# Differential queries projected with features on the partitions, with rope tables scaled by the row norm

### What does this kernel compute?

```python
HEAD_DIM = 64; DIFF_HEADS = 4; PARTIAL_ROPE_DIM = HEAD_DIM // 4      # D_MODEL = 1024

def _rotate(x, cos, sin):
    half = x.shape[-1] // 2
    x1, x2 = x[..., :half], x[..., half:]
    return jnp.concatenate([x1 * cos - x2 * sin, x1 * sin + x2 * cos], axis=-1)

def _partial_rope(x, cos, sin):
    return jnp.concatenate([_rotate(x[..., :PARTIAL_ROPE_DIM], cos, sin), x[..., PARTIAL_ROPE_DIM:]], axis=-1)

    h = _rmsnorm(x, norm_mix_g)
    proj = jnp.einsum('bsd,de->bse', h, w_in)
    dq, dk, dv, gq, gk, gv = jnp.split(proj, SPLITS, axis=-1)
    dq = _partial_rope(dq.reshape(B, S, DIFF_HEADS, 2, DIFF_QK_DIM).transpose(0, 2, 3, 1, 4), cos_p, sin_p)
    dk = _partial_rope(dk.reshape(B, S, DIFF_HEADS, 2, DIFF_QK_DIM).transpose(0, 2, 3, 1, 4), cos_p, sin_p)
    ...
    # per head and per half m: s = q k^T * scale; p = softmax(s); a = p[0] - lam * p[1]; out = a v
    # then: grouped attention, output projection, cross attention on 256 memory tokens,
    #       a convolved gated feed-forward, and a last norm
```

### What does the change do?

The differential queries of a unit are no longer projected tile by tile with tokens on the partitions. The weight tile is the stationary operand and all 208 own tokens are the moving one, so the result has features on the partitions and needs no transpose; half of the contraction is done in slot 0 and half in slot 1 (in unit 0: slots 2 and 3). The rope is then done on VectorE across partitions: the weight columns of queries and keys are put in another order on the host, so that the two halves of a rotated pair lie 32 rows apart, and the keys' rope on GpSimd reads that order. The row norm, before a scale per partition, is multiplied once into the two rope tables: a diagonal of the norms and a matmul with ones spread it over all partitions. The cosine table has ones, and the sine product zeros, in the rows that do not turn. ScalarE and VectorE then split the 208 columns into high and low parts in one step a unit.

```diff
 def unit_tiles(u):
-    if u == 0:
-        return (0, 1, *Q_TILES, *range(2, NK))
-    return (*Q_TILES, *range(NK)) if u <= GQA_UNIT else Q_TILES
+    if u in DIFF_UNITS:
+        return tuple(range(NK))
+    return (*Q_TILES, *range(NK)) if u == GQA_UNIT else Q_TILES
+
+def unit_places(u):
+    return (0, 1, *Q_TILES, *range(2, NK)) if u == 0 else (*Q_TILES, *range(NK))
...
+        if u in DIFF_UNITS and t in Q_TILES:
+            steps.append(("queries", u, t - NK))
+            if u:
+                steps.append(("qk", *unturned.pop(0)))
+                if t == Q_TILES[1]:
+                    steps.append(("query_rope", u))
+            elif t == Q_TILES[1]:
+                steps.append(("query_tables",))
+            return
...
+            if u in DIFF_UNITS and slot == (2 if u else 9):
+                steps += [("query_split", u)] if u else [("query_spread",), ("query_rope", 0), ("query_split", 0)]
...
+                elif kind == "query_tables":
+                    sp.wait_ge(x_split, split_no(Q_TILES[0]) + 1)
+                    sp.wait_ge(squared, X_SUMS["x_sum", Q_TILES[1]] + 1)
+                    sp.dma_start(q_cos[:, :], a["query_cos"]).then_inc(tables_in, 16)
+                    sp.dma_start(q_sin[:, :], a["query_sin"]).then_inc(tables_in, 16)
...
+                elif kind == "query_tables":
+                    ...
+                    nc.gpsimd.memset(q_turned[:, :], 0.0).then_inc(table_step, 1)
+                    pool.wait_ge(rstd_done, X_SUMS["x_sum", Q_TILES[1]] + 1)
+                    for t, (q0, r) in zip(Q_TILES, QT):
+                        nc.gpsimd.tensor_scalar(diag[0:r, q0:q0 + r], ident[0:r, 0:r], rstd[0:r, t:t + 1], 1.0, ALU.mult, ALU.mult).then_inc(query_diag, 1)
...
+            def queries(u, part):
+                if part == 0 and u == 1:
+                    pe.wait_ge(mean_done, X_SUMS["x_sum", NK - 1] + 1)
+                elif part == 0 and u == 2:
+                    pe.wait_ge(mem_row_done, 1)
+                elif part == 0 and u > 2:
+                    pe.wait_ge(finished, u - 2)
+                if u == 0:
+                    pe.wait_ge(x_split, split_no(Q_TILES[0]) + 1)
+                for k in range(part * KT // 2, (part + 1) * KT // 2):
+                    if u and k % 2 == 0:
+                        pe.wait_ge(w_split, u * W_PIECES + k // 2 + 1)
+                    ins = three(queries_bank(u), [((wq_hi[:, k, :], wq_lo[:, k, :]), (xq_hi[:, k, :], xq_lo[:, k, :]))], first=k == 0, last=k == KT - 1)
+                if part:
+                    ins.then_inc(queries_done, 1)
...
+                elif kind == "query_spread":
+                    pe.wait_ge(query_diag, 2)
+                    for q0, r in QT:
+                        ins = nc.tensor.matmul(ps_s[:, BANK + q0:BANK + q0 + r], ones[0:r, :], diag[0:r, q0:q0 + r], start=True, stop=True)
+                    ins.then_inc(query_spread, 1)
...
+                elif kind == "query_split":
+                    act.wait_ge(query_roped, u + 1)
+                    for m in range(2):
+                        rows = slice(m * HD, (m + 1) * HD)
+                        for z in (diff_q, diff_qz):
+                            ins = nc.scalar.mul(z[rows, u % 2, m, :], q_rot[rows, :], QK_SCALE)
+                    ins.then_inc(query_hi, 1)
...
+            def query_rope(u):
+                bank, half, shift = queries_bank(u), HD // 8, HD // 2
+                if u == 0:
+                    ...
+                    for z in (q_cos, q_sin):
+                        nc.vector.tensor_tensor(z[:, :], z[:, :], ps_s[:, BANK:BANK + WIN], ALU.mult).then_inc(table_step, 1)
+                    dve.wait_ge(table_step, 3)
+                dve.wait_ge(queries_done, u + 1)
+                if u:
+                    dve.wait_ge(query_lo, u)
+                    dve.wait_ge(query_roped, u)
+                for row in range(0, P, shift):
+                    src, other = slice(row, row + half), slice(row ^ shift, (row ^ shift) + half)
+                    nc.vector.tensor_tensor(q_turned[other, :], bank[src, :], q_sin[src, :], ALU.mult)
+                nc.vector.tensor_tensor(q_rot[:, :], bank, q_cos[:, :], ALU.mult).then_inc(dve_step, 1)
+                steps += 1
+                dve.wait_ge(dve_step, steps)
+                nc.vector.tensor_tensor(q_rot[:, :], q_rot[:, :], q_turned[:, :], ALU.add).then_inc(query_roped, 1)
...
+                elif kind == "query_split":
+                    dve.wait_ge(query_hi, u + 1)
+                    for m in range(2):
+                        rows, other = slice(m * HD, (m + 1) * HD), slice((1 - m) * HD, (2 - m) * HD)
+                        ins = nc.vector.scalar_tensor_tensor(diff_q[other, u % 2, m, :], q_rot[rows, :], QK_SCALE, f32(diff_q[rows, u % 2, m, :]), ALU.mult, ALU.subtract)
+                    ins.then_inc(query_lo, 1)
...
+    turning = HD // 8
+    one = np.r_[0:turning, 2 * turning:HD // 2 + turning, turning:2 * turning, HD // 2 + turning:HD]
+    heads = np.concatenate([one + h * HD for h in range(2 * P // HD)])
+    units = [np.concatenate([w[:, heads], w[:, 2 * P:]], 1) if u < DIFF_HEADS else w for u, w in enumerate(units)]
```

More of the change, by code:

```diff
@@ L108, in attention_steps @@
     steps += [("x_square", 0), ("x", 1), ("x_square", 1)]
-    order = [*unit_tiles(0), NK + 2, NK + 3]
+    order = [*unit_places(0), NK + 2, NK + 3]
     split = [0, 1, Q_TILES[0], *range(2, NK), NK + 2, NK + 3]
@@ L129, in project @@
         if u == 0:
-            place = unit_tiles(0).index(t)
-            steps.append(("proj_begin", t))
+            place = unit_places(0).index(t)
+            if t < NK:
+                steps.append(("proj_begin", t))
             steps.append(("x_sum", t))
@@ L149, in attention_steps @@
         w_hi, w_lo = w_slots.get(u, ((1, 2, 5, 6), (3, 6, 8, 9)))
-        for slot, t in enumerate(unit_tiles(u)):
+        for slot, t in enumerate(unit_places(u)):
             if u >= 1 and slot in (4, 7):
@@ L311, in build @@
         xq_raw = at("xq_raw", [P, KT, WIN], F32, 205.25)
+        q_cos, q_sin, q_turned, q_rot = (at(n, [P, WIN], F32, 208.5 + 0.8125 * i) for i, n in enumerate(("q_cos", "q_sin", "q_turned", "q_rot")))
         sq, tmp, diag = (at(n, [P, WIN], F32, 211.75 + 0.8125 * i) for i, n in enumerate(("sq", "tmp", "diag")))
@@ L422, in build @@
         dve_step, pool_step = sem("dve_step"), sem("pool_step")
+        queries_done, query_roped, query_hi, query_lo, tables_in, table_step, query_diag, query_spread = (
+            sem(n) for n in ("queries_done", "query_roped", "query_hi", "query_lo", "query_tables_loaded", "query_tables_scaled", "query_diag", "query_rows_spread"))
         lam_sums, lam_exps, lam_done, gains_ready = sem("lambda_sums"), sem("lambda_exps"), sem("lambda_done"), sem("scaled_gains")
@@ L459, in queries_turned, with queries_bank, query_weights_used @@
             return max(last) + 1
+        def queries_bank(u):
+            return ps_m[:, 0:WIN] if u else ps_s[:, 0:WIN]
+        def query_weights_used(engine, u):
+            if u - 1 in DIFF_UNITS:
+                engine.wait_ge(queries_done, u)
+            elif u:
+                engine.wait_ge(proj_done, PROJ["proj", u - 1, Q_TILES[1]] + 1)
         def natural(u, t):
@@ L592, in weight_hi @@
                 pool.wait_ge(loaded, 16 * loads)
-                if u:
-                    pool.wait_ge(proj_done, PROJ["proj", u - 1, Q_TILES[1]] + 1)
+                query_weights_used(pool, u)
                 for j, k in enumerate((2 * i, 2 * i + 1)):
@@ L616, in rope @@
                     pool.wait_ge(roped, n)
+                if u in DIFF_UNITS:
+                    halved = lambda z: z.rearrange("p (h s e) -> p h s e", s=2, e=HD // 2)[:, :, :, 0:half]
+                    x, ra, rb = halved(natural(u, t)[0:r, 0:P]), halved(work[0:r, 0, 0:P]), halved(work[0:r, 1, 0:P])
+                    both = cos[0:r, t, :].rearrange("p (s e) -> p s e", s=2).unsqueeze(1).to_broadcast([r, heads, 2, half])
+                    nc.gpsimd.tensor_tensor(ra, x, both, ALU.mult).then_inc(pool_step, 1)
+                    for side in range(2):
+                        factor = sin[0:r, t, side * half:(side + 1) * half].unsqueeze(1).to_broadcast([r, heads, half])
+                        nc.gpsimd.tensor_tensor(rb[:, :, side, :], x[:, :, 1 - side, :], factor, ALU.mult).then_inc(pool_step, 1)
+                    steps += 3
+                    pool.wait_ge(pool_step, steps)
+                    nc.gpsimd.tensor_tensor(x, ra, rb, ALU.add).then_inc(roped, 1)
+                    return
                 nc.gpsimd.tensor_tensor(ra, x, cos[0:r, t, :].unsqueeze(1).to_broadcast([r, heads, width]), ALU.mult).then_inc(pool_step, 1)
@@ L650, in _ @@
                     rows_rstd(*what)
+                elif kind == "query_tables":
+                    pool.wait_ge(x_split, split_no(Q_TILES[0]) + 1)
+                    pool.wait_ge(squared, X_SUMS["x_sum", Q_TILES[1]] + 1)
```

(54 more changed lines are left out.)

### What did one profiled run look like?

One profiled execution on the slowest core, in us unless ns is written; L12 is line 12 of the kernel. 1 busy time (PEld: TensorE's weight loads), 2 busy tenths in 40 slices (PEclk: granted clock), 3 DMA queues, 4 the chain that ended last, 5 costly groups with the idle time before them and its releaser, 6 DMA issues.

```text
span 635.6 us, 14417 instructions; the slowest of 8 cores (624.2 to 635.6 us)
## 1 busy us (share of the span) xinstructions
PE 571.2 (90%) x4478; PEld 553.8 (87%) x4478; DVE 444.0 (70%) x842; ACT 356.2 (56%) x822; POOL 242.5 (38%) x487
## 2 busy tenths in 40 slices
PE   2787899989989878889999989999999999999994
PEld 1787889979879768879999889999999999999994
DVE  4887666573673673778877676556599999996552
ACT  4573545554546563657666563546476666665550
POOL 3567576575683783273222102420013333230000
PEclk9888889999999996979999997999999999999997
DMA  8445002001020024332343344334366666667631
GB/s 230 154 150 141 27 26 75 27 26 52 26 75 2 26 85 140 101 101 68 100 154 101 100 134 119 132 144 161 98 208 210 198 206 200 193 191 232 201 116 54
DMA packets 25338, 76.01 MB, mean 120 GB/s; under 512 B 3632, under 2 KB 6704, under 8 KB 25136
## 3 DMA queue, kind: packets, MB, share of 16 engines
q1 hardware_dynamic: 25264, 75.09, 38.3%
HBM read 74.24 MB, written 0.84 MB: 118 GB/s over the span
## 4 chain that ended last, share of the span: by engine, by line
PE 48%; DVE 22%; issue 13%; POOL 7%; ACT 7%; DMA 1%; DVEq 1%; ACTq 0%; POOLq 0%; SPq 0%
DVE blk_lo L1494 6%; PE bank L829 6%; PE bank L773 4%; PE bank L774 4%; PE bank L775 4%; PE bank L746 4%; DVE conv L1684 4%; PE bank L748 3%; PE bank L747 3%; PE bank L830 3%; PE turned L889 3%; DVE up L1692 2%; PE ps_o L916 2%; PE ps_s L746 1%; DVE neg_max L1524 1%
## 5 line engine op out<-in xcount | busy, mean ns | idle before, releaser
L1494 DVE TENSOR_TENSOR blk_lo<-blk_raw,blk_hi 128x1024 fp32r<-128x1024 f32 (+1 forms) x104 | 125.4, 1209 | 19.7 <-ACT blk_hi L1166 19.3
L1166 ACT CAST blk_hi<-blk_raw 128x1024 fp32r<-128x1024 f32 (+1 forms) x108 | 110.4, 1025 | 26.4 <-PE bank L830 18.2
L773 PE MATMUL bank<-wkv_hi,xk_hi 128*128 128x256 f32 x320 | 96.3, 301 | 17.0 <-DVE xk_lo L1389 11.9
L774 PE MATMUL bank<-wkv_lo,xk_hi 128*128 128x256 f32 x320 | 93.3, 292 | 0.0
L775 PE MATMUL bank<-wkv_hi,xk_lo 128*128 128x256 f32 x320 | 93.2, 291 | 0.0
L773 PEld LDWEIGHTS bank<-wkv_hi,xk_hi 128*128 128x128 f32 x320 | 64.0, 200 | 19.1 <-issue 18.0
L735 POOL TENSOR_TENSOR gated<-conv 128x206 f32<-128x206 f32 x22 | 33.1, 1504 | 85.7 <-DVE conv L1686 77.3
L774 PEld LDWEIGHTS bank<-wkv_lo,xk_hi 128*128 128x128 f32 x320 | 64.2, 201 | 0.8
L775 PEld LDWEIGHTS bank<-wkv_hi,xk_lo 128*128 128x128 f32 x320 | 64.1, 200 | 0.0
L746 PE MATMUL bank<-h_hi,blk_hi 128*128 128x208 f32 x224 | 63.5, 283 | 0.0
L748 PE MATMUL bank<-h_hi,blk_lo 128*128 128x208 f32 x224 | 63.0, 281 | 0.0
(11 more groups left out here) (264 smaller groups left out, 1937.5 us busy)
## 6 DMA issues: line engine op xcount, KB each, us to landing
blk_raw<-in_blocks SPq DMA_DIRECT2D x100, 512.0 KB, 4.6
w_raw<-in_w_in_units SPq DMA_DIRECT2D x22, 384.0 KB, 3.3
x_raw<-in_x_turned SPq DMA_DIRECT2D x8, 512.0 KB, 7.8
blk_raw<-in_blocks SPq DMA_DIRECT2D x8, 384.0 KB, 3.9
x_raw<-in_mem_turned SPq DMA_DIRECT2D x2, 512.0 KB, 5.0
mem_raw<-in_mem_turned SPq DMA_DIRECT2D x1, 1024.0 KB, 6.9
xq_raw<-in_window_turned SPq DMA_DIRECT2D x1, 832.0 KB, 11.0
x<-in_window_turned SPq DMA_DIRECT2D x1, 832.0 KB, 5.1
```

The source lines that it names most:

```text
L773: nc.tensor.matmul(out, x[0][:, k, :], w_hi[:, k, :], start=k == 0, stop=False)
L774: nc.tensor.matmul(out, x[0][:, k, :], w_lo[:, k, :], start=False, stop=False)
L1166: nc.scalar.copy(blk_hi[:, b % RING, 0:k, :], blk_raw[:, b % RAWS, 0:k, :]).then_inc(blk_hi_done, 1)
L1494: nc.vector.tensor_tensor(blk_lo[:, b % RING, 0:k, :], blk_raw[:, b % RAWS, 0:k, :], f32(blk_hi[:, b % RING, 0:k, :]), ALU.subtract).then_ ...
```

### How fast was the old version?

| | |
|---|---|
| median of 3 runs | 640.77 us (634.41 to 642.45) |
| the profiled execution | 637.12 us |
| its span, slowest core (4) | 635.6 us; the cores lie between 624.2 and 635.6 us |
| mean granted TensorE clock, core 4 | 0.955 |
| busy over the span | PE 90%, PE's weight load 87%, VectorE 70%, ScalarE 56%, GpSimd 38% |
| 16 to 40 us (unit 0) | PE 20.78, VectorE 20.89, ScalarE 15.23, GpSimd 11.41 us; clock 0.86 |
| 40 to 60 us (end of unit 0) | PE 15.35, VectorE 18.00, ScalarE 10.15, GpSimd 15.32 us; clock 0.91 |
| 60 to 80 and 80 to 100 us | PE 16.87 and 18.88 us, VectorE 11.57 and 13.05 us; clock 0.82 and 0.92 |
| 100 to 120 and 120 to 140 us (unit 2 about) | PE 19.00 and 18.37 us, VectorE 10.01 and 13.93 us; clock 1.00 |
| 60 to 220 us together | PE 143.3 of 160 us; VectorE between 9.93 and 13.93 us in each 20 us |
| the queries of one unit, copies and rope | ScalarE 2 copies of 0.37 us and 8 of 0.22 to 0.27 us; GpSimd 8 operations of 0.22 to 0.29 us |
| PE, waits 60 to 220 us | scores for the exponential 8.0 us, transposes of probabilities for VectorE 3.4 us, the spread of a head's norm for GpSimd 2.1 us |

### Faster or slower?

New time over old: 1.0116, so slower.

| | before | with the change |
|---|---|---|
| median | 636.10 us (634.41 to 646.62, 21 runs) | 644.99 us (637.41 to 655.90, 21 runs) |
| ratio to before | 1 | 1.0116, 95% interval 1.0099 to 1.0134 |
| profiled execution | 637.12 us | 637.41 us |

What follows compares the result with a forecast made beforehand. TensorE was taken to bound the three later differential units, while in unit 0 it waits for others. The sum: 640.8 - 6 (units 1 to 3) - 1.5 (unit 0) + 0.5 (table scaling, bank wait) = 633.8 us, range 627 to 640.5 us.

Steps and rivals of the forecast that it cites:

- TensorE's saving, 1.8 us a unit and 6 us over units 1 to 3 with the transposes: Units 1 to 3: the queries' matmuls fall from 4.46 to 2.7 us; less 0.2 us for transposes, 2.0 us a unit.
- Unit 0 gains 1.5 us: Unit 0: queries' copies and rope leave ScalarE and GpSimd, some 2 us each, of which 1.5 us count for the end.
- VectorE's price, at most 3.4 us a unit: VectorE, per unit: eight operations of at most 430 ns replace four of about 289 ns or less, 2.3 us more.
- So I expect them to hide.: VectorE's new passes, 2.3 us more a unit, cost no time, as the queries are needed a whole unit later.
- Slots 1 and 2 as a free place, with no transposed key tile pending: VectorE's new passes come at slots 1 and 2, where it is busy only 10 to 14 of 20 us.
- The table scaling and a wait for the shared bank at unit 3, about 0.5 us: Scaling the rope tables and one wait for the shared bank at unit 3 give back about 0.5 us.
- The way to the other side: VectorE, 18 of 20 us busy at unit 0's end, passes 2.3 us a unit to TensorE: 646 us; no own chance.

### Why was the prediction wrong?

The kernel became 1.2% slower, 7.4 us by the ratio 1.0116 (1.0099 to 1.0134), where 1% faster was forecast. The main cause is where the new steps of the queries stand in the list of steps, above all VectorE's passes. Each engine works its part off in order, and the rope and split of the queries stand ahead of the maximum over the scores, on which the exponential and then the next scores wait. Moving these steps, with all passes kept, brings nearly all of it back: with unit 0's rope and split moved from the end of slot 9 into slots 8 and 9 the ratio is 1.004 (1.0003 to 1.0077), and with the split of the later units moved from slot 2 to slot 8 as well it is 0.9993 (0.9962 to 1.0024). The first maximum over scores starts at 76.1 us before the change, 81.6 us with it and 76.9 us in that last kernel (medians of eight cores). A moved split takes ScalarE's four copies along, and no run separates the two engines' share.

The first maximum of head 3 comes 8.4 us later with the change than before it. In six further kernels, with waits taken away or steps moved or left out, it comes 6.2, 4.9, 3.0 and 1.3 us later and 0.2 and 3.3 us earlier, and their ratios fall in the same order: 1.0088, 1.006, 1.004, 1.0008, 0.9993 and 0.9884.

Step by step:

- **TensorE's saving, 1.8 us a unit and 6 us over units 1 to 3 with the transposes.** Near as a price: the queries' matmuls of a unit took 4.46 us before and 2.81 us with the change, 1.65 us less; matmuls with 208 columns follow each other after 0.11 us, as those with 128 did. As time it was too high: with rope and split of units 1 to 3 left out, units 2 and 3 gave 3.1 us together and unit 1 nothing that shows. The Trainium skill, Perfetto Trace Analysis, Optimizing Tensor Performance, says that larger matmuls are more efficient than smaller ones when possible; the trace agrees, with 24 wide ones in 2.81 us for 48 narrower ones in 4.46 us.
- **Unit 0 gains 1.5 us.** Borne out in the one execution profiled: the mean of its last tile came 1.4 us earlier (63.7 against 65.1 us, medians of the cores), with a scatter of about 1 us between executions.
- **VectorE's price, at most 3.4 us a unit.** Right as a bound: four passes over eight partitions 1.52 us, product and sum 0.38 us each, two low halves 0.75 us, 3.0 us in all. The Trainium skill, VectorE: DVE Perf Modes, section on the TRN2 errata, gives (N + 151) / 0.96 ns for a float32 add of two tensors and calls it exact at N of 512 and 2,048; an estimate by that page for 208 elements is 374 ns. The trace has 371 ns for 8 partitions and 375 ns for 128, in products with a PSUM operand, which is near that; so the eight rows cost as much as the whole tile.
- **"So I expect them to hide."** This is the step that failed. It argued from a busy share of 10 to 14 us in 20 us and from the fact that the queries are needed a whole unit later. Neither says what stands behind a pass in the queue. At the border of units 0 and 1 the ropes, tables and splits of two units, 6.8 us, stood between the mean of unit 0's last tile and the first maximum, and that stretch grew from 11.0 to 17.9 us. The 1.4 us gained in unit 0 became a loss of 5.5 us. With unit 0's rope and split moved ahead the stretch is 13.5 us, with the later units' split moved as well 12.7 us, and with rope and split of units 1 to 3 left out 11.2 us.
- **Slots 1 and 2 as a free place, with no transposed key tile pending.** The same failure, smaller. In slot 2 the split, with its wait for four ScalarE copies, delays the maximum; from the last score matmul to the maximum it took 2.1 us in unit 3, before 0.9 us. In slot 1 a transposed key tile is still split right ahead of the rope (from 159.07 us in unit 3), and the rope delays the low part of the probabilities. TensorE's waits for the exponential and for that low part went from 3.9 to 7.7 us between 100 and 200 us on one core. The distance between the first maxima of heads 0 and 3 grew from 124.3 to 127.0 us; by the forecast it had to fall by 4 us, 2.0 us for each of units 2 and 3, which lie between them.
- **The table scaling and a wait for the shared bank at unit 3, about 0.5 us.** The waits came at unit 1 instead and were much longer, 11.4 us in all on one core. But they were mostly the shadow of VectorE's queue: with both taken away 8.7 us of other waits, 4.8 us of them for VectorE, took their place. The stretch from the last mean to the first maximum, in which the longer one lay, fell from 17.9 to 17.8 us, and that mean came 0.9 us earlier, within the scatter of about 1 us. By the ratio that kernel is 1.0088 (1.0051 to 1.0124) against 1.0116, within the noise.
- **The way to the other side.** It was named: VectorE passes 2.3 us a unit on to TensorE, which gives 646 us, 5.2 us more than the 640.8 us of before, outside the range and with no chance of its own. The direction and mechanism are what came. That the sum lies near the measured 645.0 us is partly luck: the start value was a median of three runs, where 21 runs have 636.1 us, and the cost sat not evenly in the units but for two thirds at the first border (5.5 of the 8.4 us by which head 3 was late).

How much the amount of VectorE's work costs, apart from its place: with rope and split of units 1 to 3 left out the distance between those maxima is 121.2 us, with all of them kept and the split in slot 8 it is 123.2 us. These 2.0 us are volume, the rope's place in slot 1 or its waits on the shared bank; no run separates them. With that work left out 3.1 of the 4 us expected of units 2 and 3 appear, beside a longer wait for GpSimd's diagonal (2.7 against 1.9 us on one core between 100 and 205 us). Over the whole run that kernel gains 7.4 us (0.9884, 0.9834 to 0.9933), of which only 3.3 us show at the first maximum of head 3; where the rest comes from is open. TensorE's lower clock behind the border is part of the loss too, and no run prices it by itself.

### What carries over to other kernels?

Engines that take their steps from one list work them off in order, so price a pass on a helper engine by what stands behind it in that queue, not by the engine's busy share: find the next step there that the bounding engine waits for and count the new passes, and their own waits for third engines, ahead of it. The third engine has a queue of its own: here ScalarE's copies stood behind two steps that waited for TensorE. A result that is needed late can be computed early in the wrong place; put it where no maximum, mean or low part of the critical chain stands behind. And do not take the longest wait of the bounding engine for the cause before its releaser's own timeline has been read.

### What did the runs show of the hardware?

VectorE took as long for 8 partitions of 208 columns (371 ns) as for 128 (375 ns), so a rope that touches 32 of 128 rows in four pieces cost 1.52 us, four times the product over the whole tile. With 10.04 us of matmul work in 20 us (60 to 80 us, with most of two waits of 4.6 and 6.8 us) TensorE's granted clock was 0.69 in that stretch and 0.89 in the next; before the change, with 16.72 us of work, it was 0.83 and 1.00. The distance from the second to the third maximum of head 0 was 7.9 us with the change and 6.2 us before. For head 1, at a granted clock of 1.00 in both, it was 7.0 and 6.3 us, so by estimate the lower clock has at most 1.0 of these 1.7 us.
